# mLSTM scores made once per head in four banks, and decay rows of passes three to eight read back from DRAM

**Profiler page.** The page is one execution under the profiler, slowest core; times in us unless marked ns, Lnnn a source line. Parts: engine busy times, 40 slices in busy tenths (PEclk is TensorE's granted clock), DMA queues, the critical chain, the costliest instruction groups (busy, mean ns, idle before and its releaser), DMA issues.

```text
span 1658.0 us, 20295 instructions
## 1 busy us (share of the span) xinstructions
PE 1635.0 (99%) x7871; PEld 1312.6 (79%) x7871; DVE 1081.9 (65%) x1362; ACT 736.2 (44%) x971; POOL 225.6 (14%) x243
## 2 busy tenths in 40 slices
PE   6999999999999999999999999999999999999999
PEld 3888778888898887887666788886688888888887
DVE  2888887544475577786766855548768876642464
ACT  3543333222375235646776433548822454531241
POOL 0005100050220000001666100004600000000000
PEclk9999999999999999999999999999999999999999
DMA  9544422222222242225664222220032222222222
GB/s 381 197 185 175 159 77 80 99 102 102 102 102 83 96 152 81 95 84 176 230 211 170 76 102 74 96 102 26 2 127 88 91 102 102 94 86 100 102 102 102
DMA packets 30223, 195.32 MB, mean 118 GB/s; under 512 B 3376, under 2 KB 3856, under 8 KB 9904
## 3 DMA queue, kind: packets, MB, share of 16 engines
q1 hardware_dynamic: 26240, 167.66, 28.4%
q10 hardware_dynamic: 3888, 26.38, 4.0%
HBM read 189.66 MB, written 4.36 MB: 117 GB/s over the span
## 4 chain that ended last, share of the span: by engine, by line
PE 91%; DVE 4%; ACT 2%; issue 1%; DMA 1%; POOL 0%; ACTq 0%; SPq 0%; DVEq 0%; POOLq 0%
PE bank1to L1822 14%; PE bank1to L1824 14%; PE bank1to L1823 14%; PE bank L1822 13%; PE bank L1824 12%; PE bank L1823 12%; PE bank L2278 2%; PE bank1to L2394 1%; PE bank L2420 1%; PE bank L2406 1%; DMA x<-x_in 1%; DVE w_lo L994 1%; PE bank L2112 1%; PE bank1to L2094 1%; PE bank L1930 1%
## 5 line engine op out<-in xcount | busy, mean ns | idle before, releaser
L458 ACT ACTIVATE w_hi<-raw 128x2048 fp32r<-128x2048 f32 (+1 forms) x133 | 247.3, 1860 | 311.1 <-DMA raw<-slabs 298.7
L994 DVE TENSOR_TENSOR w_lo<-raw,w_hi 128x2048 fp32r<-128x2048 f32 (+1 forms) x125 | 290.7, 2326 | 99.6 <-ACT w_hi L458 96.2
L1822 PE MATMUL bank<-h,w_hi 128*128 128x512 f32 (+1 forms) x736 | 291.1, 396 | 0.9 <-ACT qa L458 0.7
L1823 PE MATMUL bank<-h,w_hi 128*128 128x512 f32 (+1 forms) x736 | 285.9, 388 | 0.0
L1824 PE MATMUL bank<-h,w_lo 128*128 128x512 f32 (+1 forms) x736 | 285.7, 388 | 0.0
L1822 PEld LDWEIGHTS bank<-h,w_hi 128*128 128x128 f32 x736 | 138.2, 188 | 35.9 <-issue 8.0
L1824 PEld LDWEIGHTS bank<-h,w_lo 128*128 128x128 f32 x736 | 138.2, 188 | 28.8
L1823 PEld LDWEIGHTS bank<-h,w_hi 128*128 128x128 f32 x736 | 138.3, 188 | 28.4 <-issue 1.2
L1822 PE MATMUL bank1to<-h,w_hi 128*128 128x512 f32 (+1 forms) x416 | 159.9, 384 | 0.0
L1824 PE MATMUL bank1to<-h,w_lo 128*128 128x512 f32 (+1 forms) x416 | 159.3, 383 | 0.0
L1823 PE MATMUL bank1to<-h,w_hi 128*128 128x512 f32 (+1 forms) x416 | 159.3, 383 | 0.0
(11 more groups left out here) (513 smaller groups left out, 2753.7 us busy)
## 6 DMA issues: line engine op xcount, KB each, us to landing
raw<-slabs SPq DMA_DIRECT2D x127, 1024.0 KB, 4.9
ada_chunk<-ada ACTq DMA_DIRECT2D x24, 1024.0 KB, 6.9
p<-sum_rows SPq DMA_DIRECT2D x32, 640.0 KB, 5.3
x<-x_in SPq DMA_DIRECT2D x4, 1024.0 KB, 9.3
spill_x<-x SPq DMA_DIRECT2D x1, 2048.0 KB, 10.9
x<-spill_x SPq DMA_DIRECT2D x2, 1024.0 KB, 5.8
out<-x SPq DMA_DIRECT2D x8, 256.0 KB, 2.0
raw<-slabs SPq DMA_DIRECT2D x2, 768.0 KB, 4.1
```

Of the source, the lines that this page charges most:

```text
L458: return act.activation(out, in_, f, **kw)
L994: do.tell(dve.tensor_tensor(w_lo[:, n % SLOTS, part], raw[:, n % SLOTS, part], w_hi[:, n % SLOTS, part].bitcast(f32), ALU.subtract), "w_sp ...
L1822: pe.matmul(out, w[0], a[0], start=start, stop=False)
L1823: pe.matmul(out, w[0], a[1], start=False, stop=False)
```

**Starting point.**

| | before |
|---|---|
| median time of 3 runs | 1659.68 us |
| profiled execution: its own time, span of its trace | 1660.22 us, 1658.0 us |
| TensorE matmul busy | 1635.0 us, 99% |
| VectorE busy | 1081.9 us, 65% |
| ScalarE busy | 736.2 us, 44% |
| chain that ended last | TensorE 91%, VectorE 4%, ScalarE 2% |
| granted TensorE clock | 9 tenths or more in all 40 slices |

**Task.**

```python
def _mlstm_scan(q, k, v, log_i, log_f):      # one direction; q is already scaled
    ...
        b = jnp.cumsum(lf, axis=-1)
        d = b[..., :, None] - b[..., None, :] + li[..., None, :]
        d = jnp.where(tril, d, -jnp.inf)
        inter = b + m[..., None]
        m_t = jnp.maximum(inter, jnp.max(d, axis=-1))
        w = jnp.exp(d - m_t[..., None])
        ...
        s = jnp.einsum('bhtd,bhsd->bhts', q_c, k_c) * w
        num = (jnp.einsum('bhts,bhse->bhte', s, v_c) + ...)
        den = jnp.sum(s, axis=-1) + ...
        h = num / jnp.maximum(jnp.abs(den), jnp.exp(-m_t))[..., None]
    ...

    h_fwd = _mlstm_scan(qh, kh, vh, log_i[0], log_f[0])
    h_bwd = flip(_mlstm_scan(flip(qh), flip(kh), flip(vh), flip(log_i[1]), flip(log_f[1])))
    hm = h_fwd + h_bwd
```

**Patch.** The scores of a head are made once, all 512 x 512, in banks 2 to 5, and serve the forward and the backward pass. TensorE spreads only the first head's two decay rows, both ahead of pass 0, into banks 6 and 7, which the value products use too; so the value product of pass 0 now waits for the exponentials of pass 1. The rows of the other six passes are written once to DRAM and read back, spread over all partitions, into `p1`; ScalarE takes the exponentials in place. VectorE multiplies scores in four pieces in place of three.

```diff
@@ -186,6 +186,7 @@
     cpad = at("cpad", [2, S + 4], f32, 0)
     cacc = at("cacc", [2, S], f32, 4 * K + 256)
     p2 = [at(f"p2_{n}", [1280], f32, off) for n, off in enumerate((A + 93 * K, A + 98 * K, 0, 5 * K, 10 * K, A + 88 * K))]
+    decay_rows = nc.dram_tensor("decay_rows", (2 * H1, 1280), f32, kind="Internal").ap()
     sum_rows = nc.dram_tensor("sum_rows", (SSD_H, 1280), f32, kind="Internal").ap()
     drow = at("drow", [4, S], f32, A + 88 * K)
     acum = at("acum", [S], f32, A + 97 * K)
@@ -282,9 +283,6 @@
             used += hi - lo
         return out
 
-    def score_rows(back):
-        return ((4, 0, 256), (3, 256, 768), (2, 768, 1280)) if back else ((2, 0, 512), (3, 512, 1024), (4, 1024, 1280))
-
     def diagonals(a, back):
 
         first, wide = (P, a[:, 2 * P:]) if back else (7 * P, a[:, 0:8 * P])
@@ -293,6 +291,8 @@
         far = wide[:, :, 3 * P:] if back else wide[:, :, 0:P]
         return far, near
 
+
+    score_banks, first_row_banks = [banks[n] for n in (2, 3, 4, 5)], [banks[n] for n in (6, 7)]
 
     pool_banks, turn_banks = [banks[n] for n in (2, 3, 5, 6)], [banks[n] for n in (7, 2, 3, 5)]
 
@@ -387,6 +387,14 @@
                 sp.dma_start(p2[hd % len(p2)][:], sum_rows[hd:hd + 1, :].to_broadcast([P, 1280]))\
                   .then_inc(sem(f"row_in{hd % len(p2)}"), 16)
 
+            def decay_row(n):
+                head, back = n // 2, n % 2
+
+                sp.wait_ge(sem("pv1_done"), n - 1)
+                row = H1 * back + head
+                sp.dma_start(p1[:, back, :], decay_rows[row:row + 1, :].to_broadcast([P, 1280]))\
+                  .then_inc(sem(f"decay_in{back}"), 16)
+
             for n in range(N_SLABS):
                 if n == SLAB0["xbc"] + 5:
 
@@ -395,7 +403,7 @@
                         sp.dma_start(sum_rows[:, used:used + hi - lo], acum[0:SSD_H, lo:hi]).then_inc(sem("rows_out"), 16)
                 if n == SLAB0["z"] + 1:
 
-                    sp.wait_ge(sem("rows_out"), 16 * TOK)
+                    sp.wait_ge(sem("rows_out"), 3 * 16 * TOK)
                     sp.wait_ge(sem("small_turned"), 2)
                     sp.wait_ge(sem("conv_done"), 15)
                     for hd in range(2):
@@ -412,6 +420,17 @@
                 if n == 1:
 
                     sp.wait_ge(sem("ada_in6"), 16)
+                if n == 6:
+
+                    sp.wait_ge(sem("log_rows"), 1)
+                    for back in range(2):
+                        for j, lo, hi, used in paired(back):
+                            sp.dma_start(decay_rows[H1 * back:H1 * back + H1, used:used + hi - lo],
+                                         neg_max[32 * back:32 * back + H1, lo:hi]).then_inc(sem("rows_out"), 16)
+                if n == 7:
+                    sp.wait_ge(sem("rows_out"), 2 * 16 * TOK)
+                for row in {7: (2,), 8: (3, 4), 9: (5,), 10: (6,), 11: (7,)}.get(n, ()):
+                    decay_row(row)
                 if n == 3:
 
                     sp.wait_ge(sem("gates_done"), 1)
@@ -646,12 +665,13 @@
             def exponentials1(n):
                 head, back = n // 2, n % 2
                 r = 32 * back + head
-                act.wait_ge(sem("bc1_done"), n + 1)
-                if n >= 2:
-
-                    act.wait_ge(sem("pv1_done"), n - 1)
+                if n < 2:
+                    act.wait_ge(sem("bc1_done"), n + 1)
+                else:
+                    act.wait_ge(sem(f"decay_in{back}"), 16 * head)
                 for j, lo, hi, used in paired(back):
-                    ins = fn(p1[:, back, used:used + hi - lo], banks[5][:, lo:hi], ACT.Exp, bias=a_col[:, j, r:r + 1])
+                    part = p1[:, back, used:used + hi - lo]
+                    ins = fn(part, first_row_banks[back][:, lo:hi] if n < 2 else part, ACT.Exp, bias=a_col[:, j, r:r + 1])
                     if used + hi - lo < 1280:
                         do(ins)
                     else:
@@ -1248,10 +1268,10 @@
                 head, back = n // 2, n % 2
                 place = p1[:, back, :]
                 dve.wait_ge(sem("e1_made"), n + 1)
-                dve.wait_ge(sem("s1_done"), n + 1)
-                for bank, lo, hi in score_rows(back):
-
-                    do(dve.scalar_tensor_tensor(place[:, lo:hi], place[:, lo:hi], 1.0, banks[bank][:, 0:hi - lo], ALU.min, ALU.mult))
+                dve.wait_ge(sem("s1_done"), head + 1)
+                for j, lo, hi, used in paired(back):
+                    part = place[:, used:used + hi - lo]
+                    do(dve.scalar_tensor_tensor(part, part, 1.0, score_banks[j][:, lo:hi], ALU.min, ALU.mult))
                 keep = (keep_low if back else keep_up).unsqueeze(1).to_broadcast([P, 2, P])
                 two, two_more = diagonals(place, back)
                 do(dve.tensor_tensor(two, two, keep, ALU.mult))
@@ -2077,22 +2097,16 @@
             last.then_inc(sem("small_turned"), 1)
 
             def broadcast(n):
-                r = 32 * (n % 2) + n // 2
-                if n:
-
-                    pe.wait_ge(sem("e1_made"), n)
-                pe.matmul(banks[5][:], pick1[:, r:r + 1].to_broadcast([P, P]), row_parts[:], start=True, stop=True)\
+                r = 32 * n
+                pe.matmul(first_row_banks[n][:], pick1[:, r:r + 1].to_broadcast([P, P]), row_parts[:], start=True, stop=True)\
                   .then_inc(sem("bc1_done"), 1)
 
-            def pass_scores(n):
-                head, back = n // 2, n % 2
-                if n:
-
-                    pe.wait_ge(sem("p1_made"), n)
-                for j, lo, hi, used in paired(back):
-                    bank, first = [(b, used - b0) for b, b0, b1 in score_rows(back) if b0 <= used < b1][0]
-                    last = pe.matmul(banks[bank][:, first:first + hi - lo], qk[:, 4 + head, P * j:P * j + P], qk[:, head, lo:hi],
-                                     start=True, stop=True)
+            def head_scores(head):
+                if head:
+
+                    pe.wait_ge(sem("p1_made"), 2 * head)
+                for j in range(TOK):
+                    last = pe.matmul(score_banks[j][:], qk[:, 4 + head, P * j:P * j + P], qk[:, head, :], start=True, stop=True)
                 last.then_inc(sem("s1_done"), 1)
 
             def pass_values(n):
@@ -2102,7 +2116,7 @@
 
                     pe.wait_ge(sem("h1_made"), n)
                 else:
-                    pe.wait_ge(sem("cols_made"), 1)
+                    pe.wait_ge(sem("e1_made"), 2)
                 blocks = {j: (lo, used) for j, lo, hi, used in paired(back)}
                 for t in range(TOK):
                     keys = range(t, TOK) if back else range(t + 1)
@@ -2113,22 +2127,22 @@
                 last.then_inc(sem("pv1_done"), 1)
 
             pe.wait_ge(sem("bank_free"), FREED["v_0"] + 2)
-            broadcast(0)
-            pass_scores(0)
+            head_scores(0)
+            pe.wait_ge(sem("cols_made"), 1)
+            for n in range(2):
+                broadcast(n)
             for n in range(2 * H1):
                 for name, t in BESIDE[n]:
                     if name == "v_1":
                         value_tile(name, t)
                     else:
                         tile(name, t)
-                if n + 1 < 2 * H1:
-                    broadcast(n + 1)
                 pass_values(n)
-                if n + 1 < 2 * H1:
+                if n % 2 and n + 1 < 2 * H1:
                     if n + 1 == 4:
 
                         pe.wait_ge(sem("bank_free"), FREED["k_1"] + 2)
-                    pass_scores(n + 1)
+                    head_scores(n // 2 + 1)
 
             def pooled(g):
                 pe.wait_ge(sem("pooled"), g + 1)
```

**Predicted.** TensorE was taken to bound the stage: 0.7 us shift plus 5.9 stall less 1.8 puts pass 3 about 4.8 us later; savings of 1.8 and 0.7 leave about 2.4 us longer, 1662.1 us, range 1659.3 to 1666.3.

**After the run.** The edit hardly moved the run time (+0.36%).

After the change the kernel takes 1665.97 us (median of 5 runs, 1665.11 to 1666.28) against 1659.68 us before; the ratio is 1.0036, with a 95% interval of 1.0024 to 1.0047 (of the two medians alone, 1.0038). The span of the profiled execution is 1664.2 us (1658.0 before).

A forecast was written before the change was run, and what follows sets the result against it.

The forecast's parts named there:

- TensorE bounds the stage, so a removed matmul counts in full: Between 78 and 215 us TensorE waits only 1.0 us; removed scores and six spread rows are worth 4.6 us if all on the path.
- The value product of pass 0 will stand idle for about 5.9 us: In pass 0 TensorE waits for pass 1's exponentials, behind a copy, a w_hi and two issued loads on ScalarE: 5.9 us.
- 1.5 to 2 us of what is saved becomes waiting in pass 3: VectorE's chain from pass 2 to 3 gets no shorter, so about 1.5 to 2 us saved by then becomes TensorE waiting.
- The read-back rows should come in time: Decay rows read back from DRAM are asked for one tile or more ahead, so they should cause no wait.
- About 2.4 us longer in all: Over the passes: pass 3 about 4.8 us later, then two heads save 1.8 us and three spread rows 0.7 us.
- The sum: Pass 0 shifts 0.7 us, the stall adds 5.9, missing second scores return 1.8; later savings leave about 2.4 us longer.
- the tail with the lower clock: A lower TensorE clock after the idle stretch, or a late row, would cost more, toward 1666 us.
- The case held likeliest, a change within 0.2%: Whole kernel's time stays within 0.2% of before: chance 0.55, against 0.07 for faster and 0.38 for slower.

**Why the prediction was right on the wait and too low in its sum.**

The main cause: the change lets the value product of pass 0 (TensorE's 20 matmuls of the weighted scores with the values) share banks 6 and 7 with the first head's two decay rows. So it waits for the exponentials of pass 1, which ScalarE does only after a copy, the rounding of a weight block (`w_hi`) and two issued loads. That wait of 5.88 us, with the value product behind it at half clock (4.29 us in place of 2.23), comes to 7.9 us, more than the 7.0 us by which the eight passes grew (109.48 to 116.47): moving these exponentials alone ahead of the copy took 7.84 us off the passes and brought the kernel from 1665.97 us back to 1659.83 us, level with before (ratio 0.9995, interval 0.9985 to 1.0004). A second wait, of TensorE for VectorE in pass 3, with its slow stretch, kept the rest from showing as a gain: with one 2.35 us sum of VectorE moved out of that chain too, the kernel takes 1654.92 us, and the passes 104.74 us.

Point by point:

- "TensorE bounds the stage, so a removed matmul counts in full": right. With the first wait gone and the second cut to 0.78 us, the passes take 104.74 us against 109.48, 4.74 us less, where the prediction reckoned 4.6 us. The terms inside were a little off: a head's full scores took 3.04 us, not 2.8 (118.01 to 121.05, at full clock), so a head saves 0.69 us against its two former passes (1.97 and 1.76), not 0.8. That the total came out so near is in part luck, for the prediction left out a gain: behind a backward pass's scores the second matmul of the next tile began 0.63 us after the first (98.01 to 98.64 before), and with both orders changed, behind the value product, 0.32 us after it (97.21 to 97.53).
- "The value product of pass 0 will stand idle for about 5.9 us": right, 5.88 us by the trace. It was read from the order of ScalarE's work in the kernel before, since the change alters the wait, not that order.
- "1.5 to 2 us of what is saved becomes waiting in pass 3": right in kind and nearly in size; the wait of TensorE for VectorE rose from 0.59 to 2.62 us, by 2.03. VectorE worked without a gap from 121.92 to 137.91 us, and work taken off TensorE can't shorten that.
- "The read-back rows should come in time": right. With the six decay rows sent through DRAM in the kernel before, and the scores and the first two rows left as they were, the time stayed the same (0.9997, interval 0.9988 to 1.0007) and the passes 0.61 us shorter.
- "About 2.4 us longer in all": wrong, and this is the step that failed. The sum (its own terms give 2.3) priced the idle time, but left what follows it out and named a lower clock only as a tail. The passes grew by 6.99 us: pass 3 came 7.8 us later where 4.8 was reckoned, and from there 0.8 us was won back in place of 2.5. The lower clock cost 2.06 us in the value product of pass 0, 1.17 us in that of pass 3 and about 0.5 us in the scores behind it (3.53 us against 3.04): 3.7 of the 4.6 us that the sum lacked. The work ahead of pass 0's value product took 0.7 us more than the prediction allowed (1.44 against 0.7): the first head's scores took 3.14 us (84.95 to 88.09), and the two spread rows 0.87.
- Filling the wait of pass 0 with matmuls whose result nobody uses shows that term alone: the product began no earlier, the clock stayed at 1.00, the product took 2.2 us, and the passes fell by 2.13 us. The Trainium skill's page "TensorE: Matmul & The Clock Gate", section "Part 1: The HAM clock gate (the "warmup" mystery)", says that an idle TensorE drops to half its clock and gets the full one back by staying busy. The trace agrees: 0.50 granted in the 4.3 us behind the 5.9 us wait, then 0.99.
- The case held likeliest, a change within 0.2%, did not come: the kernel is 0.36% slower. The measured time, 1665.97 us, lies just inside the upper end of the range (1666.3), where the tail with the lower clock had been put. That it lies inside the range is owed to that tail and not to the sum.

**What to carry to other kernels.**

Before a buffer or bank is shared to save work, follow the engine that must free it through its whole instruction order; here a wait of 5.9 us stood behind a copy, a rounding and two issued loads that had nothing to do with it, and moving one call ahead of them cured it. Price an idle TensorE with the slow stretch that follows: here 5.9 us of idle cost 7.9. Where the next engine's chain ends the wait already, even by 0.6 us, what is saved on TensorE ahead of that point turns into waiting unless the chain is shortened too.

**What the runs showed of the hardware.**

A short wait can be followed by the lower clock as well. Behind the waits of 2.62 us (after the change), 2.63 us (with the wait of pass 0 filled) and 3.13 us (exponentials of pass 1 ahead) in pass 3, the value products ran at a mean granted clock of 0.66, 0.62 and 0.58, and took 3.50, 3.64 and 3.85 us in place of 2.33. Behind waits of 0.24, 0.59, 0.78 and 1.36 us at the same place, in other kernels of this study, the clock stayed at 1.00. In the three waits themselves it was 1.00, 1.00 and 0.97: there the loss lies almost wholly behind the wait, when TensorE is at work again, so the waits view doesn't show it; the duration of a known product does. In the 5.88 us wait of pass 0 the clock had fallen before the end (a mean of 0.80).

One trace is not every execution. With the exponentials of pass 1 ahead of the copy, two of ten executions took 1656.8 and 1657.5 us at a mean granted clock of 1.000 and 0.999, the others 1659.4 to 1660.1 us at 0.997 to 0.999. This suggests that the stretch behind the wait of pass 3 was shorter or missing in those two, which isn't shown: no trace of them was kept.
